# Prompt attention of a hybrid decoder trunk: ScalarE exponentiates the next pair before any copy, and VectorE copies each pair's first transposed set

## Chip, core and metric

The kernel runs on one core of a Trainium2 chip. Its engines work side by side, each in the order of its own queue: TensorE (PE; PEld is its weight load), VectorE (DVE), ScalarE (ACT), GpSimd (POOL) and SyncE (SP), which starts transfers. They wait for each other on semaphores. The metric is the time of one execution on the device in microseconds (us), lower is better.

## The reference

The program is one inference step of a two-layer trunk. Layer 0 mixes tokens by sparse attention and by an RWKV recurrence, layer 1 by gated linear attention; a feed-forward block follows each. 1024 prompt tokens and 8 x 8 sample tokens go through it. The change lies in the prompt's sparse attention alone. For each block of 128 queries it computes three softmaxes per head, over selected, windowed and compressed keys, and adds their gated products with the values:

```python
s = jnp.einsum('bqgrn,bngd->...')            # scores of each branch, masked
p = masked_softmax(s, mask)                  # exp(s - max) / sum
...
o = g[..., 0:1] * o_cmp + g[..., 1:2] * o_slc + g[..., 2:3] * o_win
```

With 1024 tokens there are 16 blocks of 64 keys and 16 are selected, so the selected branch is plain causal attention. The window branch sees 512 tokens back. The compressed branch has 63 keys.

## The kernel before

`nsa_prompt` goes through 64 **pairs** y = (t, r, part). t is the query block (0 to 7), r one of four head positions, and a pair covers the two key groups (gr 0 and 1) at once. Part 0 is the selected branch, with t + 1 key blocks of 128, so 128 to 1024 scores per query. Part 1 is the window branch with at most five key blocks (128 to 640 scores) plus the 63 compressed keys. The pairs alternate: part 0, part 1, part 0 and so on. `size(y)` is the number of 128-wide blocks, and the two groups together have twice as many to transpose. They are transposed in **sets** of up to four blocks (`steps`), each set into one of two PSUM banks (4 and 5 in turn). `of_pair[y]` lists a pair's sets: one set for t = 0 and for the first pair kind of t = 1, two or three in the middle, four for part 0 of t = 6 and 7, three for part 1 from t = 3 on. There are 160 sets in all.

What each engine does, in its written order:

- **TensorE**: `scores(y+1)` (L962, masks L967, compressed keys L971 and L973) into banks 0 to 3, which waits until both exponentials of pair y are through (`expd`). Then `turn` (L986) of sets 0 and 1 of pair y, then `values(y-1)` (L1001), then `turn` of the other sets of y. A set's transposes wait until the set two before it has left its bank (`moved`).
- **ScalarE**: `move` of set 0 of pair y (L1043, PSUM to SBUF, 128x512 or 128x256), `exponent(y+1, 0)` (L1031, for part 1 also L1033), `move` of set 1, `exponent(y+1, 1)`, then `move` of the sets that are left.
- **VectorE**: `weights` of both groups of y (L1081, L1084, L1087: one over the sum, times the gate), once per t a `store` of four copies (L1095, for pairs 9, 17, ... 57), then `maxima(y+1)` of both groups (L1070, for part 1 also L1072), which wait for `scored`.

The loop that repeats is therefore: scores on TensorE, maximum on VectorE, two exponentials on ScalarE, next scores.

The semaphore `moved` counts the sets that ScalarE has copied, in order. SyncE loads the caches for the sample part meanwhile; GpSimd clears two small areas once.

Of the kernel before, what the change touches and what calls it, by code (L numbers as in the profile page):

```python
# [22 lines left out]
P = 128  # L23
# [867 lines left out]
def nsa_prompt(g, d):  # L891
    nc = g.nc
    pairs = [(t, r, part) for t in range(8) for r in range(4) for part in range(2)]
# [4 lines left out]
    def size(y):  # L898
        t, r, part = pairs[y]
        return len(keys(t, part)) + part  # L900

    steps = [(y, a, min(4, 2 * size(y) - a)) for y in range(len(pairs)) for a in range(0, 2 * size(y), 4)]
    of_pair = [[x for x, s in enumerate(steps) if s[0] == y] for y in range(len(pairs))]
    with ExitStack() as ctx:
        sem = lambda s: ctx.enter_context(nc.semaphore("na_" + s))
        sb = lambda s, shape, dt=F32: ctx.enter_context(nc.sbuf_tensor("na_" + s, shape, dt))
# [2 lines left out]
        probT = [idle[:, 3584:5632].rearrange("p (s n) -> p s n", n=P), idle[:, 5632:7168].rearrange("p (s n) -> p s n", n=P)]  # L909
# [3 lines left out]
        masks = sb("masks", [P, 3, P], BF16)  # L913
        cmpmask = sb("cmpmask", [P, 8, NCMP], BF16)
        scored, maxed, expd, scaled = sem("scored"), sem("maxed"), sem("expd"), sem("scaled")
        turned, moved = sem("turned"), sem("moved")
        masks_ready, blank, summed, stored = sem("masks_ready"), sem("blank"), sem("summed"), sem("stored")
        block = ctx.enter_context(nc.Block())
        ident, causal, window = (masks[:, x, :] for x in range(3))
# [20 lines left out]
        @block.gpsimd  # L940
        def _(pool):
            for x in range(2):
                pool.memset(prob[1][:, x, 640 + NCMP:768], 0.0).then_inc(blank, 1)

        @block.tensor
        def _(pe):
            def scores(y):
                t, r, part = pairs[y]
                if y >= 1:
                    pe.wait_ge(expd, 2 * y)  # L950
                ks = keys(t, part)
                lo, n = ks[0] * P, len(ks) * P
                over = {len(ks) - 1: causal}
                if part == 1 and t >= 4:
                    over[0] = window
                f = [slice(64 * gr, 64 * gr + 64) for gr in range(2)]
                q = [g.qT[f[gr], r, t * P:t * P + P] for gr in range(2)]
                for a in range(0, n, 512):
                    m = min(512, n - a)
                    inside = [j for j in over if a <= j * P < a + m]  # L960
                    for gr in range(2):
                        mm = pe.matmul(g.ps[:, 2 * gr + a // 512, 0:m], q[gr], g.kT[f[gr], 1 + part, lo + a:lo + a + m], start=True, stop=not inside)  # L962
                for a in range(0, n, 512):
                    inside = [j for j in over if a <= j * P < a + min(512, n - a)]
                    for j in inside:
                        for gr in range(2):
                            mm = pe.matmul(g.ps[:, 2 * gr + a // 512, j * P - a:j * P - a + P], ident, over[j], start=False, stop=(j == inside[-1]))  # L967
                if part == 1:
                    out = [g.ps[:, 2 * gr + 1, 256:256 + NCMP] for gr in range(2)]
                    for gr in range(2):  # L970
                        pe.matmul(out[gr], q[gr], g.kcT[f[gr], 8, :], start=True, stop=False, skip_group_check=True)  # L971
                    for gr in range(2):
                        mm = pe.matmul(out[gr], ident, cmpmask[:, t, :], start=False, stop=True, skip_group_check=True)  # L973
                mm.then_inc(scored, 1)

            def turn(x):
                y, a, n = steps[x]
                t, r, part = pairs[y]
                m = size(y)
                pe.wait_ge(scaled, 2 * y + (a + n - 1) // m + 1)  # L980
                if x >= 2:
                    pe.wait_ge(moved, x - 1)
                for j in range(a, a + n):
                    gr, s = divmod(j, m)
                    at = 640 if part == 1 and s == m - 1 else s * P
                    mm = pe.transpose(g.ps[:, 4 + x % 2, (j - a) * P:(j - a) * P + P], prob[part][:, gr, at:at + P], g.ident)  # L986
                mm.then_inc(turned, 1)

            def values(y):
                t, r, part = pairs[y]  # L990
                n = size(y)
                pe.wait_ge(moved, of_pair[y][-1] + 1)
                if r == 0 and part == 0 and t >= 2:
                    pe.wait_ge(stored, t - 1)
                for s in range(n):
                    for gr in range(2):
                        if part == 1 and s == n - 1:
                            v = g.vc[:, 8, gr, :]
                        else:
                            v = g.vtok[:, keys(t, part)[s], (1 + part) * P + 64 * gr:(1 + part) * P + 64 * gr + 64]  # L1000
                        mm = pe.matmul(g.ps[64 * gr:64 * gr + 64, 6 + t % 2, r * P:r * P + P], v, probT[part][:, gr * n + s, :],  # L1001
                                       start=(part == 0 and s == 0), stop=(part == 1 and s == n - 1))
                mm.then_inc(summed, 1)

            pe.wait_ge(masks_ready, 1)
            scores(0)
            for y in range(len(pairs)):
                if y + 1 < len(pairs):
                    scores(y + 1)
                xs = of_pair[y]  # L1010
                for x in xs[0:2]:
                    turn(x)
                if y >= 1:
                    values(y - 1)
                for x in xs[2:]:
                    turn(x)
            values(len(pairs) - 1)

        @block.scalar
        def _(act):  # L1020
            def exponent(y, gr):
                t, r, part = pairs[y]
                i = 2 * y + gr
                n = len(keys(t, part)) * P
                b = 2 * gr
                act.wait_ge(maxed, i + 1)
                if y >= 2:
                    act.wait_ge(turned, of_pair[y - 2][-1] + 1)
                x = prob[part][:, gr, :]
                s = g.ps[:, b:b + 2, :].rearrange("p a n -> p (a n)")[:, 0:n]  # L1030
                a = act.activation(x[:, 0:n], s, ACT.Exp, bias=top[:, i % 4, 0:1], accum_out=total[:, i % 4, 0:1])  # L1031
                if part == 1:
                    a = act.activation(x[:, 640:640 + NCMP], g.ps[:, b + 1, 256:256 + NCMP], ACT.Exp, bias=top[:, i % 4, 1:2],  # L1033
                                       accum_out=total[:, i % 4, 1:2])
                a.then_inc(expd, 1)

            def move(x):
                y, a, n = steps[x]
                part = pairs[y][2]
                act.wait_ge(turned, x + 1)  # L1040
                if y >= 2:
                    act.wait_ge(summed, y - 1)
                act.activation(probT[part][:, a:a + n, :], g.ps[:, 4 + x % 2, 0:n * P].rearrange("p (a b) -> p a b", b=P), ACT.Copy)\  # L1043
                   .then_inc(moved, 1)

            act.wait_ge(blank, 2)
            exponent(0, 0)
            exponent(0, 1)
            for y in range(len(pairs)):
                xs = of_pair[y]  # L1050
                for gr in range(2):
                    for x in xs[gr:gr + 1]:
                        move(x)
                    if y + 1 < len(pairs):
                        exponent(y + 1, gr)
                for x in xs[2:]:
                    move(x)

        @block.vector
        def _(dve):  # L1060
# [14 lines left out]
            def weights(y, gr):  # L1075
# [11 lines left out]
                    m = dve.tensor_scalar(c, c, weight[:, i % 4, 1:2], gate(0), ALU.mult, ALU.mult)  # L1087
                m.then_inc(scaled, 1)

            def store(t):  # L1090
                dve.wait_ge(summed, 8 * t + 8)
                for gr in range(2):
                    for par in range(2):
                        of = g.ps[64 * gr:64 * gr + 64, 6 + t % 2, :].rearrange("p (c r b) -> p c r b", r=2, b=P)[:, :, par, :]
                        m = dve.tensor_copy(g.act[64 * par:64 * par + 64, 2 * gr:2 * gr + 2, t * P:t * P + P], of)  # L1095
                m.then_inc(stored, 1)
# [10 lines left out]
            for y in range(len(pairs)):  # L1107
                for gr in range(2):
                    weights(y, gr)
                if y % 8 == 1 and y > 8:  # L1110
                    store(y // 8 - 1)
                if y + 1 < len(pairs):
                    for gr in range(2):
                        maxima(y + 1, gr)
# [1638 lines left out]
```

## Time and profile before

| | |
|---|---|
| median of 3 runs | 4171.99 us (4170.81 to 4173.69) |
| the profiled execution's own time | 4163.56 us |
| its span | 4161.9 us |
| busy in the span: PE / DVE / ACT / POOL | 90% / 35% / 19% / 13% |
| TensorE's granted clock, mean of the span | 0.928 |
| the prompt attention | from 1176 to 1516 us of the span, 340 us |

The span is the time from the first to the last recorded instruction. In the rows further down a timeline row has the start, the length, the engine, the line, the operation with output and input, the number of instructions merged into it, and in square brackets how long the engine had been idle before and what ended that. Merged rows overlap a little, because an engine can begin an instruction shortly before the one ahead of it has ended.

### The profile page before, as it was taken

How to read it: one execution, taken by the hardware profiler on the slowest of the kernel's cores; microseconds unless marked ns; L12 is line 12 of the kernel's file. 1: busy time of each engine (PE TensorE's matmuls, PEld its weight loads, DVE VectorE, ACT ScalarE, POOL GpSimd, SP SyncE). 2: the span in 40 equal slices, each digit the busy share in tenths (PEclk: the TensorE clock that was granted, in tenths of full speed). 3: DMA queues.
4: the chain of work that ended last, by engine and by line, in shares of the span. 5: the costliest groups of instructions: out<-in, count | busy, mean ns of one | idle time of the engine just before them, and what ended most of it. 6: DMA issues, size and time to landing. Idle time of an engine off the chain costs nothing. (4 is left out here: it accounts for less than half of the span.)

```text
span 4161.9 us, 62269 instructions
## 1 busy us (share of the span) xinstructions
PE 3737.7 (90%) x26087; PEld 3159.1 (76%) x26087; DVE 1467.3 (35%) x2652; ACT 795.6 (19%) x1415; POOL 533.4 (13%) x356
## 2 busy tenths in 40 slices
PE   6698988889787865999999998999995999999996
PEld 4466676765445644999999995677674999999996
DVE  2334535333246654332223233113313332322322
ACT  1121111101035632311111112212210321111110
POOL 0000000000400001422212220000000422222221
PEclk9799998889879987999999999999995999999998
DMA  2000000010420012111111102001102111111102
GB/s 92 13 12 12 12 18 11 7 75 23 110 70 1 1 69 88 48 53 33 54 36 45 41 30 102 30 33 36 60 25 116 59 47 46 52 33 46 51 30 98
DMA packets 76592, 189.20 MB, mean 45 GB/s; under 512 B 30932, under 2 KB 45204, under 8 KB 73380
## 3 DMA queue, kind: packets, MB, share of 16 engines
q1 hardware_dynamic: 63588, 157.97, 11.3%
q0 software_dynamic: 8448, 27.27, 2.1%
q8 instruction: 151, 2.47, 0.2%
q10 hardware_dynamic: 4352, 1.05, 0.2%
q14 instruction: 53, 0.43, 0.0%
HBM read 161.34 MB, written 29.04 MB: 46 GB/s over the span
## 5 line engine op out<-in xcount | busy, mean ns | idle before, releaser
L224 PE MATMUL ps<-ff_x,ff_wh 128*128 128x384 f32 (+1 forms) x3960 | 774.9, 328 | 0.0
L224 PEld LDWEIGHTS ps<-ff_x,ff_wh 128*128 128x128 f32 x3960 | 668.8, 188 | 0.8
L224 PE MATMUL ps<-ff_x,ff_wl 128*128 128x384 f32 (+1 forms) x2112 | 465.5, 328 | 0.0
L224 PEld LDWEIGHTS ps<-ff_x,ff_wl 128*128 128x128 f32 x2112 | 360.8, 188 | 0.0
L519 DVE TENSOR_TENSOR resid<-resid,ps 128x384 f32 (+1 forms) x240 | 113.2, 527 | 383.8 <-PE ps L224 383.8
L2343 PE MATMUL ps<-act,gl_w 128*128 128x384 f32 (+1 forms) x768 | 245.6, 481 | 0.0
L224 PE MATMUL ps<-ff_hh,ff_dh 128*128 128x384 f32 (+1 forms) x1056 | 233.1, 328 | 4.6 <-DVE ff_hl L511 4.6
L224 PE MATMUL ps<-ff_hh,ff_dl 128*128 128x384 f32 (+1 forms) x1056 | 232.7, 328 | 0.0
L224 PE MATMUL ps<-ff_hl,ff_dh 128*128 128x384 f32 (+1 forms) x1056 | 232.7, 328 | 0.0
L2343 PEld LDWEIGHTS ps<-act,gl_w 128*128 128x128 f32 x768 | 148.5, 195 | 91.1 <-issue 9.5
L1657 PE MATMUL ps<-rw_up,rw_low 64*64 64x128 f32 (+1 forms) x1632 | 147.5, 271 | 46.3 <-DVE rw_tri L2029 31.3
L506 DVE TENSOR_TENSOR ff_prod<-ff_silu,ps 128x384 f32<-128x384 f32 x132 | 62.3, 527 | 349.6 <-PE ps L224 349.6
L224 PEld LDWEIGHTS ps<-ff_hh,ff_dh 128*128 128x128 f32 x1056 | 180.1, 188 | 5.8 <-DVE ff_hl L511 5.8
L224 PEld LDWEIGHTS ps<-ff_hl,ff_dh 128*128 128x128 f32 x1056 | 180.4, 188 | 0.0
L224 PEld LDWEIGHTS ps<-ff_hh,ff_dl 128*128 128x128 f32 x1056 | 180.3, 188 | 0.0
L287 POOL TENSOR_TENSOR ff_wl<-ff_w,ff_wh 128x1024 fp32r<-128x1024 f32 x44 | 111.7, 2540 | 500.4 <-ACT ff_wh L407 500.4
L499 DVE TENSOR_TENSOR ff_silu<-ff_stats,ps 128x384 f32<-128x384 f32 x132 | 62.3, 527 | 302.7 <-PE ps L224 302.2
L295 POOL TENSOR_TENSOR ff_dl<-ff_wd,ff_dh 128x512 fp32r<-128x512 f32 (+1 forms) x80 | 111.7, 1401 | 410.8 <-ACT ff_dh L415 410.8
L1721 PE MATMUL ps<-act,rw_w 128*128 128x384 f32 (+1 forms) x432 | 163.2, 511 | 0.0
L595 PE MATMUL ps<-np_w,act 128*128 128x512 f32 (+5 forms) x432 | 159.7, 529 | 0.9 <-DVE resid L670 0.9
L1657 PEld LDWEIGHTS ps<-rw_up,rw_low 64*64 64x64 f32 x1632 | 110.7, 143 | 55.7 <-DVE rw_tri L2029 33.7
L431 ACT ACTIVATE ff_silu<-ff_silu 128x1088 f32<-128x1088 f32 x44 | 49.0, 1115 | 512.7 <-DVE ff_silu L499 512.7
(549 smaller groups left out, 6143.1 us busy)
## 6 DMA issues: line engine op xcount, KB each, us to landing
ff_w<-in_wg SPq DMA_DIRECT2D x44, 512.0 KB, 3.5
ff_w<-in_wu SPq DMA_DIRECT2D x44, 512.0 KB, 3.5
ff_wd<-in_wd POOLq DMA_DIRECT2D x48, 256.0 KB, 3.0
ff_wd<-in_wd POOLq DMA_DIRECT2D x32, 320.0 KB, 3.3
ns_past<-in_cache_slc SPq DMA_DIRECT2D x64, 128.0 KB, 2.1
rw_w<-in_w_rwkv SPq DMA_DIRECT2D x14, 512.0 KB, 3.5
np_w<-in_w_nsa SPq DMA_DIRECT2D x8, 652.0 KB, 7.9
resid<-in_x SPq DMA_DIRECT2D x1, 4352.0 KB
```

The source lines that it names most:

```text
L224: mm = pe.matmul(g.ps[:, bank + c, 0:n], w[:, k, :], x[:, o:o + n], start=(first and i == 0), stop=(last and i == 2))
L287: pool.tensor_tensor(wl[0][:, :, :], w[0][:, :, :], wh[0][:, :, :].bitcast(F32), ALU.subtract).then_inc(s.gate_lo, 1)
L295: pool.tensor_tensor(dl[t][:, 0:nf, :], wd[t][:, 0:nf, :], dh[t][:, 0:nf, :].bitcast(F32), ALU.subtract).then_inc(s.down_lo, 1)
L431: act.activation(silu[:, :], silu[:, :], ACT.Silu).then_inc(s.silu_done, 1)
L499: m = dve.tensor_tensor(silu[:, o:o + n], rs[:, o:o + n], g.ps[:, c, 0:n], ALU.mult)
L506: m = dve.tensor_tensor(prod[:, o:o + n], silu[:, o:o + n], g.ps[:, 3 + c, 0:n], ALU.mult)
L519: m = dve.tensor_tensor(r, r, g.ps[:, 3 * t + c, 0:n], ALU.add)
L595: mm = pe.matmul(g.ps[0:R, b + j, 0:n], x, w[:, k, o:o + n], start=(k == 0), stop=(k == KT - 1))
L1657: mm = pe.matmul(g.ps[h, 5, P * c + 64 * x0:P * c + 64 * x1], low, up, start=True, stop=True)
L1721: mm = pe.matmul(g.ps[:, bank(j, name), 0:m], b.w[n % 2][:, k, :], g.act[:, k, o:o + m], start=(k == 0), stop=(k == KT - 1))
L2343: mm = pe.matmul(out[:, 0:n], w[:, k, :], g.act[:, k, o:o + n], start=(k == 0), stop=(k == KT - 1))
```

## The change

Three things change together. ScalarE runs `exponent(y+1, 0)` and `exponent(y+1, 1)` back to back before any copy of pair y, and then copies only the sets from the second on. VectorE copies each pair's first set, in a new `move(y)` between `weights(y, 1)` and `store`/`maxima(y+1)`. The semaphore `moved` is split in two, `moved_d` for VectorE's copies and `moved_a` for ScalarE's, and TensorE waits for whichever belongs to the set, for both before `values`.

```diff
+    later = [x for xs in of_pair for x in xs[1:]]
...
+        def moved(eng, x):
+            if x == of_pair[steps[x][0]][0]:
+                eng.wait_ge(moved_d, steps[x][0] + 1)
+            else:
+                eng.wait_ge(moved_a, later.index(x) + 1)
...
                 if x >= 2:
-                    pe.wait_ge(moved, x - 1)
+                    moved(pe, x - 2)
...
-                pe.wait_ge(moved, of_pair[y][-1] + 1)
+                moved(pe, of_pair[y][0])
+                if len(of_pair[y]) > 1:
+                    moved(pe, of_pair[y][-1])
...
             for y in range(len(pairs)):
-                xs = of_pair[y]
-                for gr in range(2):
-                    for x in xs[gr:gr + 1]:
-                        move(x)
-                    if y + 1 < len(pairs):
+                if y + 1 < len(pairs):
+                    for gr in range(2):
                         exponent(y + 1, gr)
-                for x in xs[2:]:
+                for x in of_pair[y][1:]:
                     move(x)
...
+            def move(y):
+                x = of_pair[y][0]
+                n, part = steps[x][2], pairs[y][2]
+                dve.wait_ge(turned, x + 1)
+                if y >= 2:
+                    dve.wait_ge(summed, y - 1)
+                dve.tensor_copy(probT[part][:, 0:n, :], g.ps[:, 4 + x % 2, 0:n * P].rearrange("p (a b) -> p a b", b=P)).then_inc(moved_d, 1)
...
                 for gr in range(2):
                     weights(y, gr)
+                move(y)
                 if y % 8 == 1 and y > 8:
                     store(y // 8 - 1)
```

VectorE at t = 6, before. `resid<-resid` rows are the weights of a pair of part 1, the reductions are the maxima of the next pair (part 0, 896 wide):

```order
L1081 RECIPROCAL na_weight<-na_total 128x2 [waits na_expd]
L1084 TENSOR_SCALAR resid<-resid,na_weight,gates 128x640
L1087 TENSOR_SCALAR resid<-resid,na_weight,gates 128x63
L1070 TENSOR_REDUCE na_top<-ps 128x1 [waits na_expd,na_scored] x2
L1081 RECIPROCAL na_weight<-na_total 128x1 [waits na_expd]
```

The same place in the changed kernel:

```order
L1087 RECIPROCAL na_weight<-na_total 128x2 [waits na_expd]
L1090 TENSOR_SCALAR resid<-resid,na_weight,gates 128x640
L1093 TENSOR_SCALAR resid<-resid,na_weight,gates 128x63
L1102 COPY resid<-ps 128x512 [waits na_summed,na_turned]
L1076 TENSOR_REDUCE na_top<-ps 128x1 [waits na_expd,na_scored] x2
L1087 RECIPROCAL na_weight<-na_total 128x1 [waits na_expd]
```

One copy, with a wait for the transposes (`na_turned`), now stands between the weights and the maxima.

ScalarE at t = 6, before. The 896-wide exponentials belong to a pair of part 0, the 640-wide ones with 63 behind them to the pair of part 1 that follows; `resid<-ps` are the copies:

```order
L1043 ACTIVATE resid<-ps 128x512 [waits na_summed,na_turned]
L1031 ACTIVATE resid,na_total<-ps,na_top 128x896 [waits na_turned,na_maxed]
L1043 ACTIVATE resid<-ps 128x512 [waits na_summed,na_turned]
L1031 ACTIVATE resid,na_total<-ps,na_top 128x896 [waits na_turned,na_maxed]
L1043 ACTIVATE resid<-ps 128x512 [waits na_summed,na_turned] x2
L1031 ACTIVATE resid,na_total<-ps,na_top 128x640 [waits na_turned,na_maxed]
L1033 ACTIVATE resid,na_total<-ps,na_top 128x63
```

The same place in the changed kernel:

```order
L1040 ACTIVATE resid,na_total<-ps,na_top 128x896 [waits na_turned,na_maxed] x2
L1052 ACTIVATE resid<-ps 128x512 [waits na_summed,na_turned] x2
L1040 ACTIVATE resid,na_total<-ps,na_top 128x640 [waits na_turned,na_maxed]
L1042 ACTIVATE resid,na_total<-ps,na_top 128x63
L1040 ACTIVATE resid,na_total<-ps,na_top 128x640 [waits na_turned,na_maxed]
```

The two exponentials stand together; the first copy is gone from ScalarE and the second has moved behind them. TensorE's instructions keep their order, only the semaphores that they wait for are others.

## Rows read from the trace of the kernel before

**Rows 1.** Busy time by stretch: whole stage, with instructions, clock, DMA share, GB/s.

```profile
core 0: us, PE busy (x) PEld busy (x) DVE busy (x) ACT busy (x) POOL busy (x), PEclk, DMA share, GB/s
1176.00:1516.00 340.00, 273.92 (x2512) 189.24 (x2512) 211.56 (x549) 189.63 (x545) 0.00 (x0) 0.91 0.07 20
```

**Rows 2.** Waits of that stage: who waited for whom, total, times, longest.

```profile
ACT resid L1043 <- PE ps L986: 139.0, 65, 3.4
DVE na_top L1070 <- PE ps L973: 40.9, 32, 1.8
```

**Rows 3.** Timeline at t = 6: scoring, maximum, exponentials of one pair of part 0.

```profile
1445.65 0.89 ACT L1043 ACTIVATE resid<-ps 128x512 f32<-128x512 f32 x2
...
1445.84 1.77 PE L962 MATMUL ps<-kT,qT 64*128 64x512 f32 x8 [0.57 <-ACT resid L1033]
...
1447.66 1.04 PE L986 MATMUL ps<-const,resid 128*128 128x128 f32 x8
1447.87 2.09 DVE L1070 TENSOR_REDUCE na_top<-ps 128x1 f32<-128x896 f32 x2 [0.97 <-PE ps L967]
1448.31 0.60 ACT L1043 ACTIVATE resid<-ps 128x512 f32<-128x512 f32 x1 [1.77 <-PE ps L986]
...
1448.99 1.01 ACT L1031 ACTIVATE resid<-ps,na_top 128x896 f32<-128x896 f32 x1
...
1449.99 0.59 ACT L1043 ACTIVATE resid<-ps 128x512 f32<-128x512 f32 x1
...
1450.46 1.01 ACT L1031 ACTIVATE resid<-ps,na_top 128x896 f32<-128x896 f32 x1
...
1451.62 1.35 PE L962 MATMUL ps<-kT,qT 64*128 64x512 f32 x8 [0.65 <-ACT resid L1031]
```

**Rows 4.** Timeline at t = 1: maximum, copies and exponentials, 256 wide.

```profile
1235.70 0.76 DVE L1070 TENSOR_REDUCE na_top<-ps 128x1 f32<-128x256 f32 x2
1236.38 0.60 ACT L1043 ACTIVATE resid<-ps 128x512 f32<-128x512 f32 x1 [1.69 <-PE ps L986]
...
1236.87 0.47 ACT L1031 ACTIVATE resid<-ps,na_top 128x256 f32<-128x256 f32 x1
...
1237.32 0.38 ACT L1043 ACTIVATE resid<-ps 128x256 f32<-128x256 f32 x1
...
1237.59 0.48 ACT L1031 ACTIVATE resid<-ps,na_top 128x256 f32<-128x256 f32 x1
```

**Rows 5.** Groups by line and shape: busy us, mean ns, idle before.

```profile
L2047 DVE COPY rw_wg<-ps 128x512 f32<-128x512 f32 x16 | 11.1, 691 | 11.0 <-PE ps L1652 11.0
L1070 DVE TENSOR_REDUCE na_top<-ps 128x1 f32<-128x1024 f32 x8 | 9.4, 1219 | 3.6 <-PE ps L967 3.5
L1070 DVE TENSOR_REDUCE na_top<-ps 128x1 f32<-128x128 f32 x16 | 4.2, 285 | 6.7 <-PE ps L973 5.2 <-PE ps L967 1.5
L1072 DVE TENSOR_REDUCE na_top<-ps 128x1 f32<-128x63 f32 x64 | 13.6, 212 | 0.0
```

**Rows 6.** Timeline at t = 3: a pair with the store, and later pairs.

```profile
1288.35 1.13 PE L962 MATMUL ps<-kT,qT 64*128 64x512 f32 x4 [1.64 <-ACT resid L1033]
...
1289.26 1.72 DVE L1095 COPY act<-ps 64x256 f32<-64x256 f32 x4
...
1293.72 1.30 PE L962 MATMUL ps<-kT,qT 64*128 64x512 f32 x4 [1.75 <-ACT resid L1031]
...
1300.20 1.13 PE L962 MATMUL ps<-kT,qT 64*128 64x512 f32 x4 [0.98 <-ACT resid L1033]
...
1304.50 1.13 PE L962 MATMUL ps<-kT,qT 64*128 64x512 f32 x4 [0.68 <-ACT resid L1031]
...
1309.95 1.13 PE L962 MATMUL ps<-kT,qT 64*128 64x512 f32 x4 [1.42 <-ACT resid L1033]
...
1314.26 1.13 PE L962 MATMUL ps<-kT,qT 64*128 64x512 f32 x4 [0.69 <-ACT resid L1031]
```

**Rows 7.** The clock behind that pair, and at an earlier gap.

```profile
1295.00:1296.00 1.00, 1.00 (x10) 0.69 (x9) 0.00 (x0) 0.00 (x0) 0.00 (x0) 0.50 0.00 0
...
1255.78 0.92 PE L962 MATMUL ps<-kT,qT 64*128 64x384 f32 x4 [2.13 <-ACT resid L1031]
```

More of the change, by code:

```diff
@@ L915, in nsa_prompt @@
         scored, maxed, expd, scaled = sem("scored"), sem("maxed"), sem("expd"), sem("scaled")
-        turned, moved = sem("turned"), sem("moved")
+        turned, moved_d, moved_a = sem("turned"), sem("moved_d"), sem("moved_a")
         masks_ready, blank, summed, stored = sem("masks_ready"), sem("blank"), sem("summed"), sem("stored")
@@ L1043, in move @@
                 act.activation(probT[part][:, a:a + n, :], g.ps[:, 4 + x % 2, 0:n * P].rearrange("p (a b) -> p a b", b=P), ACT.Copy)\
-                   .then_inc(moved, 1)
+                   .then_inc(moved_a, 1)
             act.wait_ge(blank, 2)
```

## The prediction, made before the changed kernel ran

> **What bounds the kernel now.** I read the page's summary first: TensorE is busy 90% of the span, so elsewhere nothing that this change touches could matter. The change lies in one stage, so I went to the busy time by stretch. In its 340 us [rows 1] TensorE is busy 273.92 us at a mean clock of 0.91, VectorE 211.56 and ScalarE 189.63. No engine is full. Three engines at 56 to 81% mean a loop of waits, so next come the waits: ScalarE's copies wait 139.0 us for transposes, and VectorE's maxima 40.9 us for scores of part 1 alone [rows 2]. The timeline of one pair shows the loop [rows 3]. Scores start at 1445.84. The first maximum starts at 1447.87, when they are done, and needs about 1.09 us (half of the 2.09 that both take, a little overlap added). The first exponential starts at 1448.99, the second at 1450.46, and the next scores at 1451.62. What takes time there is scores 2.03, maximum 1.12, and 2.63 from the first exponential to the next scores, in sum 5.78 us. The copy of set 0 (1448.31 to 1448.91) ends before the maximum is ready and costs nothing. The copy of set 1 lies between the exponentials and costs 0.47: 1450.46 less 1449.99.
>
> At narrow pairs it is another wait that ends last [rows 4]. The maximum starts at 1235.70 and takes 0.42, but ScalarE is with the copy of set 0 from 1236.38 and exponentiates from 1236.87: there the copy sets the start. The 256-wide copy between the exponentials costs 0.27 (1237.59 less 1237.32).
>
> **What the change takes off.** Set 1 leaves the space between the exponentials: 0.48 for four blocks, 0.27 for two, nothing where there is only one set. Set 0 leaves ScalarE ahead of the first exponential, which frees 0.49 (1236.87 less 1236.38) at narrow pairs and nothing at wide ones.
>
> **What it adds on the path.** VectorE's queue is strict, and its new copy stands ahead of the maxima. That copy waits for the transposes of set 0, and TensorE does these behind the scores. So the maximum, which today starts with the end of the scores, now starts after transposes and copy. ScalarE's copy starts 0.44 after the maximum (1448.31 less 1447.87 in [rows 3]), and VectorE could start its own at that moment. The copy is not in this stage today. The nearest row is VectorE's copy of 128x512 from PSUM in another stage, 691 ns [rows 5]; less some 0.08 that the next instruction overlaps (two 1.09 maxima in 2.09), it holds the maximum back by 0.61. The lower bound is ScalarE's 0.49 for the same tile, the upper one the full 0.69; I take 0.61, since engine, shape and memory agree with the row.
>
> The Trainium skill (VectorE: DVE Perf Modes, section The DRAIN you can't avoid) says that the next VectorE operation cannot issue until the pipeline is empty. By that rule the copy would hold the maxima back by its full length and the sum would be 5 us higher. The trace shows the overlap of two maxima in [rows 3], so I go by it.
>
> **The pair, step by step.** Wide pairs, where the maximum ends last today: 0.45 + 0.61 more in front of it, 0.48 less between the exponentials, so +0.58 each. Narrower ones, where the copy ends last today: the first exponential now waits for transposes, copy and maximum instead of transposes and copy. That adds the maximum M, 0.04 for the signal and 0.12 for the slower copy, and takes away set 1. M grows evenly from 0.285 us at 128 to 1.219 at 1024, and part 1 has 0.13 more for its 63 columns (212 ns less the overlap) [rows 5]. Over the 63 steps from one pair to the next, grouped by t of the pair whose sets are moved, four steps score part 1 and four part 0, the last of these of the next t:
>
> - t = 0 (one set, nothing saved): 4 x 0.52 + 3 x 0.44 + 0.58 = 4.0
> - t = 1: 4 x 0.71 + 3 x 0.32 + 0.45 = 4.2
> - t = 2: 4 x 0.59 + 3 x 0.23 + 0.37 = 3.4
> - t = 3: 4 x 0.50 + 3 x 0.37 + 0.50 = 3.6
> - t = 4: 4 x 0.58 + 3 x 0.50 + 0.58 = 4.4
> - t = 5 and 6: 8 x 0.58 each = 9.3; t = 7: 7 x 0.58 = 4.1
>
> In sum **33 us**.
>
> **The fourth set.** Part 0 of t = 6 and 7 has four sets. TensorE's transposes of set 3 wait for set 1 to leave its bank, and they stand ahead of the next scores. Today set 1 leaves between the exponentials and nothing waits. Now it leaves behind both. ScalarE can start a copy 0.19 before the scores would start (1445.65 against 1445.84 in [rows 3]) and needs 0.60, so set 3 starts 0.46 late. Transposing takes 0.13 a block (8 in 1.04), two blocks at t = 6 and four at t = 7. Next scores are late by 0.73 and by 0.99, four times each: **+7 us**. What could cover this is the time in which TensorE has nothing else, but it has done its values by then.
>
> **The store.** Seven pairs have four copies of 1.72 in front of the maxima on VectorE, 1.75 with the hand-over [rows 6]. Today they run while TensorE still scores. That step lasts 5.37 at t = 3 (1288.35 to 1293.72) against 4.31 without a store (1309.95 to 1314.26), so 1.07 is exposed. Now the store starts after the copy, so after the scores, and is exposed whole: +0.68 more. The same difference of starts for the seven stores, the first at t = 1 and the last at t = 7, gives 5.4 us exposed of 12.3 in all, so **+7 us**.
>
> **The clock.** After TensorE had been idle for 1.75 us before 1293.72 and for 2.13 before 1255.78, its granted clock fell to 0.50, the 1.2 GHz level [rows 6, 7]; after 1.64 before 1288.35 it stayed at 2.4. The step in the fall lasted 6.48 (1293.72 to 1300.20) against 5.45 (1304.50 to 1309.95): 1.03 dearer. Gaps grow by what the sum gives. The four stores that do not lose the clock today get gaps of over 2.6, and of the steps with 1.4 to 1.65 today some eight reach 2. I take eight more falls at 0.8, **+6 us**; none and thirty are the ends, 0 to 25.
>
> Everything else costs nothing visible: two waits in place of one ahead of 64 `values`, no DMA moved, SP's and POOL's queues untouched. VectorE has 40 us more of work in 340 with 128 free, ScalarE as much less.
>
> **Sum.** 33 + 7 + 7 + 6 = 53 us on a span of 4161.9, whose own time of 4163.56 is 8 below the median of 4171.99. On that median: **4225 us**, +1.3%.
>
> **Rivals.**
> *The loop is held by ScalarE's work.* If the transposes of set 0 were done by the time that the scores end, VectorE's copy would fit into the 56 us in which it waits for scores today, and the loop would lose its copies between the exponentials: about 52 x 0.47, less than 25 us, 4172 - 20 = 4152. For it: ScalarE's copies do lie between exponentials. Against: TensorE transposes after scoring, in both orders, so the copy cannot start before. It decides where the copy ends before the scores do: set 0 would have to be transposed some 1.05 us (0.44 + 0.61) earlier than it is.
> *Delay and relief cancel.* If VectorE's copy started at once with the maxima or were as short as 0.3, the wide pairs would be near zero: 4172 within 8. Against: 691 ns, and a strict queue.
> *Less than I count.* No more falls of the clock, stall of the fourth set hidden, copy as short as ScalarE's: 33 - 6 + 7 = 34, so 4206.
> *The clock stays low.* If most steps of t = 1 to 5 lose the clock, 25 to 30 falls at 0.8 to 1.03 come instead of 8: 4172 + 47 + 27 = 4246. For it: gaps become 1.9 to 2.2 there. Against: at the wide pairs the gap is only 0.35 to 0.9 and grows to 1.4.
> The Trainium skill (TensorE: Matmul & The Clock Gate, section A second HAM failure mode: psum-queue depth-cycling) describes a kernel whose short idle spells between groups of matmuls send the clock down and up again; that is this rival, and the trace shows it twice already.
>
> **How the numbers follow.** Forecast (4212 to 4238) 0.57, clock stays low (4238 to 4270) 0.19, less than I count (4185 to 4212) 0.16, cancel 0.04, ScalarE's work 0.04. The range from 4198 to 4256 leaves out the two small rivals and some of the tails, about 0.2. A measurement of this kernel can tell 0.2%, 8 us, from no change: faster by more 0.04, within 0.04, slower 0.92.
>
> **What would show it.** Right: the first maximum of a wide pair starts about 1.05 after the end of the scores, ScalarE's two exponentials touch, VectorE's copy takes 0.69; the step of [rows 3] grows from 5.78 to about 6.4; ahead of the scores behind part 0 of t = 7 TensorE waits for ScalarE's copy; the store pairs start their maxima after 1.75 more; the stage lasts about 393 us. Wrong: maxima that start with the end of the scores (then the first rival), steps that grow by under 0.3, or a mean clock in the stage under 0.85, which would mean the last rival.

## The result and the profile after

The changed kernel is slower: 4245.18 us median of four runs (4244.05 to 4258.96) against 4172.84 for the kernel before. The ratio is 1.018, with a 95% interval of 1.0158 to 1.0202. The profiled execution took 4244.05 us, its span is 4242.4 us. The stage from the first scores to the last store now lasts 406.6 us (1182.23 to 1588.87) instead of 339.3 (1176.60 to 1515.85), so 67.4 us of the growth lie in it. It starts 5.6 us later than in the profile of before and the rest behind it takes 7.5 us longer. Nothing in those parts was changed, and over the profiles of this study the start of the stage lies between 1174.9 and 1193.6 us and the rest behind it lasts 2646.1 to 2656.8 (2646.1 in the profile of before, 2653.5 now), so these 13 us count as variation between executions. The two medians differ by 72.3.

The busy time by stretch answers to [rows 1]. TensorE's granted clock in the stage fell from 0.91 to 0.84:

```profile
core 0: us, PE busy (x) PEld busy (x) DVE busy (x) ACT busy (x) POOL busy (x), PEclk, DMA share, GB/s
1182.00:1588.00 406.00, 299.94 (x2512) 203.84 (x2512) 246.06 (x608) 158.38 (x481) 0.00 (x0) 0.84 0.06 17
```

The waits of the stage (who, for whom, total us, times, longest) answer to [rows 2]:

```profile
ACT resid L1040 <- DVE na_top L1078: 119.6, 32, 5.5
DVE resid L1102 <- PE ps L993: 119.2, 64, 4.4
ACT resid L1040 <- DVE na_top L1076: 117.9, 31, 7.0
...
PE ps L993 <- ACT resid L1052: 16.5, 9, 2.0
...
DVE na_top L1076 <- PE ps L974: 0.7, 1, 0.7
```

The wait for the transposes has moved with the copy, from ScalarE (139.0) to VectorE (119.2, in all 64 pairs). Every first exponential but one now waits for a maximum, 237.5 us in all where it was 5.9. VectorE's wait for scores is gone because the copy's wait stands ahead of it. New is TensorE's own wait for ScalarE's copies, 16.5 us in nine places: the fourth sets and the last pair.

The timeline of the same pair as in [rows 3] (t = 6, r = 3, part 0), now from 1500.35 to 1506.69:

```profile
1499.26 1.58 ACT L1052 ACTIVATE resid<-ps 128x512 f32<-128x512 f32 x3
1500.01 0.41 PE L993 MATMUL ps<-const,resid 128*128 128x128 f32 x2 [2.02 <-ACT resid L1052]
1500.35 1.77 PE L969 MATMUL ps<-kT,qT 64*128 64x512 f32 x8
...
1502.18 1.04 PE L993 MATMUL ps<-const,resid 128*128 128x128 f32 x8
1502.82 0.69 DVE L1102 COPY resid<-ps 128x512 f32<-128x512 f32 x1 [2.33 <-PE ps L993]
...
1503.43 2.08 DVE L1076 TENSOR_REDUCE na_top<-ps 128x1 f32<-128x896 f32 x2
1504.55 1.01 ACT L1040 ACTIVATE resid<-ps,na_top 128x896 f32<-128x896 f32 x1 [3.71 <-DVE na_top L1076]
...
1505.55 1.01 ACT L1040 ACTIVATE resid<-ps,na_top 128x896 f32<-128x896 f32 x1
1506.54 1.07 ACT L1052 ACTIVATE resid<-ps 128x512 f32<-128x512 f32 x2
1506.69 1.35 PE L969 MATMUL ps<-kT,qT 64*128 64x512 f32 x8 [1.21 <-ACT resid L1040]
```

Count from the scores' start. The maxima began 2.03 behind it, now 3.08 (1503.43 less 1500.35): 0.44 for the transposes and 0.61 for the copy (1503.43 less 1502.82). The exponentials touch (1504.55, 1505.55), which gives back 0.47. The step is 6.34 us, was 5.78. The first two rows show the fourth set: TensorE had been idle for 2.02 us, transposes two blocks only after ScalarE's copy, and only then scores.

### The profile page after: what moved, and what is told of

Its sections match the earlier page's. It is cut to its first block and busy times, and to the rows that moved or that the text cites. A ratio compares the mean times of both kernels' runs of the same rounds, so it can differ in the third digit from the quotient of the medians.

```text
span 4242.4 us, 62315 instructions
## 1 busy us (share of the span) xinstructions
PE 3774.9 (89%) x26087; PEld 3182.4 (75%) x26087; DVE 1503.7 (35%) x2716; ACT 764.7 (18%) x1351; POOL 532.5 (13%) x356
## 3 DMA queue, kind: packets, MB, share of 16 engines
q10 hardware_dynamic: 4352, 1.05, 0.2%
## 5 line engine op out<-in xcount | busy, mean ns | idle before, releaser
L969 PE MATMUL ps<-kT,qT 64*128 64x512 f32 (+3 forms) x384 | 90.9, 586 | 89.6 <-ACT resid L1040 51.0
```

## Where the 67 us are

I compared the start of each group of scores with the same one of before. That gives 62 steps. Steps of the same shape at the full clock agree to 0.02 us, so a surplus over its kind can be told from the step's own growth:

| term | predicted | measured |
|---|---|---|
| every pair, t = 0 to 7 (t = 7: seven steps predicted, six measured) | 4.0, 4.2, 3.4, 3.6, 4.4, 4.6, 4.6, 4.1 | 3.9, 4.1, 3.2, 3.5, 4.3, 4.6, 4.6, 3.6 |
| the same in sum | 33 | 31.8 (62 of 63 steps) |
| fourth set | 7 for eight pairs, 5.9 for seven | 7.1 (0.92 at t = 6, 1.13 at t = 7; seven of eight) |
| store | 7 | 6.9 (in the two that also lost the clock, split by their kind) |
| clock | 6 | 18.5 |
| last scores to the end of the stage | 1.6 (the eighth fourth set and the 63rd step, inside the 7 and the 33) | 3.1, of it 1.5 at the full clock (run 1) |

Without the clock the terms add up to 47.3 us (31.8 + 7.1 + 6.9 + 1.5) where 47 were predicted. Between the last scores and the end of the stage the mean clock is 0.90; in run 1 below, with 1.00, that stretch is 1.6 us shorter, so the clock took about 20 us in all.

The clock's surplus in the 62 steps sits in fourteen of them. The largest is the step behind the store of t = 5. Busy time by stretch, that step and a later step of the same shape (which does the same 55 matmuls):

```profile
core 0: us, PE busy (x) PEld busy (x) DVE busy (x) ACT busy (x) POOL busy (x), PEclk, DMA share, GB/s
1420.31:1429.04 8.73, 7.99 (x55) 5.68 (x55) 4.25 (x12) 3.23 (x11) 0.00 (x0) 0.64 0.00 0
1434.82:1441.43 6.61, 5.16 (x55) 3.83 (x55) 4.25 (x12) 3.23 (x11) 0.00 (x0) 1.00 0.01 2
```

VectorE and ScalarE do the same in both. Only TensorE differs, 7.99 busy against 5.16, at a clock of 0.64 against 1.00, and the step is 2.12 us longer. Ahead of it TensorE had been idle for 2.83 us, where it was 1.43 before the change:

```profile
1420.31 2.50 PE L969 MATMUL ps<-kT,qT 64*128 64x512 f32 x8 [2.83 <-ACT resid L1040]
```

## Experiments

Each run is compared with runs of the kernel before on the same chip, whose medians were 4174.8 to 4175.1 us; for the changed kernel itself it was 4172.84, so a difference between it and a run is uncertain by some 2 us. The diffs are against the changed kernel unless said otherwise.

**Run 1: the store behind the maxima.**

```diff
                 move(y)
-                if y % 8 == 1 and y > 8:
-                    store(y // 8 - 1)
                 if y + 1 < len(pairs):
                     for gr in range(2):
                         maxima(y + 1, gr)
+                if y % 8 == 1 and y > 8:
+                    store(y // 8 - 1)
```

> The changed kernel with VectorE's four store copies behind the next maxima instead of ahead of them. Queue theory (VectorE's maxima are late by whatever stands ahead of them): the seven store steps lose their whole 1.75 us, 12 us, and some of the clock falls behind them, 3 to 8 us: 4225 to 4232 against 4245 for the changed kernel. Rival (the slowdown is in the engines' speed, not in the order): no change, 4245.

Measured 4215.04 us (ratio 1.0097, 1.0080 to 1.0114), 30 less than the changed kernel and more than expected. At t = 5 the store step is now 0.36 *shorter* than before the change, where it was 1.40 longer: 1.76 us, one store. The step behind it, 2.71 us longer in the changed kernel, is 0.58 longer, as its full-clock siblings are, and its clock is 1.00 where it was 0.64:

```profile
1403.75:1410.35 6.60, 5.16 (x54) 3.82 (x54) 5.54 (x15) 3.22 (x11) 0.00 (x0) 1.00 0.00 0
```

In the two profiles, whose own times differ by 24.3 us (4244.05 and 4219.80), the 62 steps are 46.3 us longer than before against 64.3. So 18 us can be placed: the stores, and fewer or other falls. The rest of the 30 us is not placed.

**Run 2: the copy of the first set behind the maxima.**

```diff
                 for gr in range(2):
                     weights(y, gr)
-                move(y)
                 if y % 8 == 1 and y > 8:
                     store(y // 8 - 1)
                 if y + 1 < len(pairs):
                     for gr in range(2):
                         maxima(y + 1, gr)
+                move(y)
```

> The changed kernel with VectorE's copy of the first set behind the next maxima, all else the same. Queue theory: the maxima start with the end of the scores again, each step loses 0.3 to 0.5 us against the kernel before (the copy between the exponentials is gone), at t = 0 to 3 up to 0.7, and only the pairs with four sets stay slower, by 0.25 to 0.5: 4147, clearly faster than before. Rival (VectorE's copy from PSUM disturbs the others, or the back-to-back exponentials bring nothing): 4172 or more.

Measured 4146.78 us (0.9936, 0.9920 to 0.9953): the position of one copy in VectorE's queue is worth 98 us. Timeline of the same pair:

```profile
1420.41 1.77 PE L969 MATMUL ps<-kT,qT 64*128 64x512 f32 x8
...
1422.44 2.09 DVE L1076 TENSOR_REDUCE na_top<-ps 128x1 f32<-128x896 f32 x2 [1.86 <-PE ps L974]
...
1424.44 0.68 DVE L1102 COPY resid<-ps 128x512 f32<-128x512 f32 x1
1424.57 1.01 ACT L1040 ACTIVATE resid<-ps,na_top 128x896 f32<-128x896 f32 x1
...
1425.27 0.63 PE L993 MATMUL ps<-const,resid 128*128 128x128 f32 x4 [0.31 <-DVE resid L1102]
1425.56 1.08 ACT L1052 ACTIVATE resid<-ps 128x512 f32<-128x512 f32 x2
1425.83 0.70 PE L969 MATMUL ps<-kT,qT 64*128 64x512 f32 x2
```

The maxima start 2.03 behind the scores again, and the step is 5.42 instead of 5.78. It is not the full 0.48 shorter; TensorE's third set now waits 0.31 for VectorE's late copy, which fits, though no run takes that wait away. The copy itself takes as long as in the changed kernel. So neither the copy's length nor its engine made the changed kernel slow, but what stood behind it. Both four-set kinds stay slower, by 0.43 and 0.65.

**Run 3: the second set back between the exponentials.**

```diff
+                xs = of_pair[y]
                 if y + 1 < len(pairs):
-                    for gr in range(2):
-                        exponent(y + 1, gr)
-                for x in of_pair[y][1:]:
+                    exponent(y + 1, 0)
+                for x in xs[1:2]:
+                    move(x)
+                if y + 1 < len(pairs):
+                    exponent(y + 1, 1)
+                for x in xs[2:]:
                     move(x)
```

> The changed kernel with ScalarE's copy of the second set back between the two exponentials. Queue theory: 47 steps pay 0.48 (0.27 where the copy has two blocks) again, 23 us, and the eight pairs with four sets lose their stall of 0.9 to 1.1, 8 us: 4259 or so. Rival (the second exponential waits for the second maximum anyway, so the copy's place is free): 4237, faster than the changed kernel by the stall alone.

Measured 4255.11 us (1.0201, 1.0184 to 1.0218), 10 slower than the changed kernel where 14 were expected. Wide steps are 1.08 longer than before instead of 0.59, which is 0.49 for one copy:

```profile
1512.38 1.77 PE L969 MATMUL ps<-kT,qT 64*128 64x512 f32 x8 [0.57 <-ACT resid L1042]
...
1516.58 1.01 ACT L1040 ACTIVATE resid<-ps,na_top 128x896 f32<-128x896 f32 x1 [3.48 <-DVE na_top L1080]
...
1517.58 0.59 ACT L1052 ACTIVATE resid<-ps 128x512 f32<-128x512 f32 x1
...
1518.06 1.01 ACT L1040 ACTIVATE resid<-ps,na_top 128x896 f32<-128x896 f32 x1
...
1519.21 1.13 PE L969 MATMUL ps<-kT,qT 64*128 64x512 f32 x4 [1.69 <-ACT resid L1040]
```

Of the four-set steps, three at t = 6 are 1.06 or 1.07 longer than before instead of 1.50: the stall is gone and the copy is paid again. The fourth, behind the store, and the three of t = 7 also ran at a granted clock of 0.78 to 0.80 (1.9 to 2.6 longer than before), so at t = 7 the stall's going is not seen by itself. For wide pairs both parts of the reordering of ScalarE do what the prediction said: the early exponential gives back 0.49, the fourth set costs 0.92 at t = 6. Their sum is a gain, so the order of ScalarE helps and the place on VectorE harms.

**Run 4: the wait alone.** Against the kernel before:

```diff
                 if y + 1 < len(pairs):
+                    dve.wait_ge(turned, of_pair[y][0] + 1)
                     for gr in range(2):
                         maxima(y + 1, gr)
```

> The kernel before, with nothing added but VectorE waiting for the transposes of the first set before its maxima. It measures the wait without the copy. Queue theory: +0.45 us in wide steps, 0 to 0.3 in narrow ones, some 16 us in all and 2 to 4 more for the clock: 4188 to 4192. Rival (only the copy costs, the wait for the transposes is hidden): 4173 to 4177.

Measured 4191.83 us (1.0045, 1.0027 to 1.0062). Without any copy on VectorE, waiting for the transposes costs 0.43 to 0.48 in the steps of t = 5 to 7, 0.24 to 0.48 at t = 3 and 4 and up to 0.25 before that, where the clock did not change as well. In the seven steps with a store it costs nothing (at most 0.01), because the store stands ahead of the maxima there already. Over the 62 steps it is 17.4 us. Its timeline shows VectorE and ScalarE released together:

```profile
1462.88 0.60 ACT L1043 ACTIVATE resid<-ps 128x512 f32<-128x512 f32 x1 [1.77 <-PE ps L986]
1462.88 2.09 DVE L1070 TENSOR_REDUCE na_top<-ps 128x1 f32<-128x896 f32 x2 [1.42 <-PE ps L986]
```

Runs 3 and 4 together give the copy's own price, 1.08 less 0.47: 0.61, the value that the prediction took from another stage's row.

**Run 5: filling TensorE's gaps.** Four transposes of the identity, whose results nobody reads, ahead of the next scores. Against the changed kernel:

```diff
                 for x in xs[2:]:
                     turn(x)
+                t = y // 8
+                if t == 0 or y % 8 >= 2:
+                    if t >= 1:
+                        pe.wait_ge(stored, t)
+                    for j in range(4):
+                        pe.transpose(g.ps[:, 6 + (t + 1) % 2, 0:P], g.ident, g.ident)
```

> The changed kernel with four extra transposes of the identity (results unused, into the idle one of the two output banks) on TensorE ahead of the next scores, in all pairs of t = 0 and in pairs 2 to 7 of every later t. They do nothing but shorten TensorE's idle time by 0.53 us a pair at the full clock. Clock theory: the falls that do not follow a store go, some 8 of the 18 us that the steps show above the undisturbed ones: 4233 to 4240. Rival (the dear steps have another cause): no fewer dear steps, and the extra work costs, 4245 to 4260.

Measured 4234.92 us (1.0148, 1.0131 to 1.0165): more work, 10 us less time. Four of its five runs lie between 4229.2 and 4235.3 and the fifth at 4255.6, those of the changed kernel between 4243.7 and 4259.0, so the gain is likely but the two intervals touch. Its profile was of the slowest of its five runs (4255.61), so it cannot place the gain; what it shows is that two steps of t = 1 which had been 2.08 and 2.07 longer than before are 0.70 and 1.01 longer, that the falls behind stores stay, and that at t = 6 and 7 the filling found no gap and cost. The filling shortens the idle time and adds work at once, so it cannot tell which of the two the clock follows, and this run is weak evidence for the size.

**Run 6: ScalarE's order alone.** Against the kernel before:

```diff
                 xs = of_pair[y]
-                for gr in range(2):
-                    for x in xs[gr:gr + 1]:
-                        move(x)
-                    if y + 1 < len(pairs):
+                if y + 1 < len(pairs):
+                    for gr in range(2):
                         exponent(y + 1, gr)
-                for x in xs[2:]:
+                for x in xs:
                     move(x)
```

> The kernel before with only ScalarE's order changed: both exponentials first, then all the pair's copies, the first set's too; VectorE as before. Queue theory: up to t = 3 the steps are 0.3 to 1.0 us shorter, some 19 us; from t = 4 on TensorE's third set waits for the first copy behind both exponentials, which costs 1.0 us against the 0.48 saved, four sets 1.3 to 1.5, some 18 us: near 4172 in all, 4162 to 4182. Rival (ScalarE's order alone is what made the changed kernel slow): 4200 or more.

Measured 4169.07 us (0.9987, 0.9978 to 0.9997), 6 us less than the kernel before and, as expected, near a draw of two halves. In its profile the steps of t = 0 to 3 are 16.2 us shorter in sum, those of t = 4 to 7 18.2 longer. Why, at t = 5: TensorE waits for the first set's copy, which stands behind both exponentials:

```profile
1361.44 1.08 ACT L1043 ACTIVATE resid<-ps 128x512 f32<-128x512 f32 x2
1362.17 0.63 PE L986 MATMUL ps<-const,resid 128*128 128x128 f32 x4 [1.41 <-ACT resid L1043]
1362.73 1.35 PE L962 MATMUL ps<-kT,qT 64*128 64x512 f32 x8
```

So a second engine for the first set is of use; the question is only where in its queue.

**Run 7: both moved late, four-set pairs as before.** VectorE does weights, maxima, copy, store; ScalarE keeps the second set's copy between the exponentials where a pair has four sets:

```diff
+                xs = of_pair[y]
+                early = 1 if len(xs) == 4 else 0
                 if y + 1 < len(pairs):
-                    for gr in range(2):
-                        exponent(y + 1, gr)
-                for x in of_pair[y][1:]:
+                    exponent(y + 1, 0)
+                for x in xs[1:1 + early]:
+                    move(x)
+                if y + 1 < len(pairs):
+                    exponent(y + 1, 1)
+                for x in xs[1 + early:]:
                     move(x)
...
-                move(y)
-                if y % 8 == 1 and y > 8:
-                    store(y // 8 - 1)
                 if y + 1 < len(pairs):
                     for gr in range(2):
                         maxima(y + 1, gr)
+                move(y)
+                if y % 8 == 1 and y > 8:
+                    store(y // 8 - 1)
```

> VectorE: weights, maxima of the next pair, copy of the first set, store. ScalarE: both exponentials together, except that pairs with four sets have the second set's copy between them. Queue theory: the run with the late copy alone gave 4147; the four-set pairs lose their 0.43 to 0.64 (4 us), the stores their exposed 5 us less what they then hold up in the weights: 4138 to 4143. Rival (store behind the copy delays the weights by as much): 4147 or more.

Measured 4143.31 us (0.9935, 0.9919 to 0.9952). Its 62 steps are 32.7 us shorter than before, those of run 2 were 26.2. The medians of the two runs are too close to rank them. Four-set steps are back at their old length (0.00 instead of 0.43 and 0.65), except the ones behind a store, which are 0.62 longer at t = 6 and 0.76 at t = 7. What the store's new place gives depends on t. At t = 5 its step is 1.20 shorter than before where it was 0.26 shorter in run 2, and the step behind it loses 0.49 of that. At t = 6 and 7 the store's step is as in run 2 (1.06 and 0.92 shorter, 1.05 and 0.92 there), so nothing was left to gain, and the step behind it pays. There the rival was right: a store behind the copy holds up the next weights.

**Run 8: the same with filled gaps**, the edit of run 5.

> The run before this one plus the four extra transposes on TensorE as in the other filled run. Clock theory: idle gaps shrink further, the clock may rise in t = 0 or 1 where it is at 1.2 GHz for some 50 us; each pair there is 0.8 to 1.4 us dearer than at 2.4 GHz: 4125 to 4138. Rival (gaps are already short enough there and the clock stays low for another reason): 4140 to 4155, the extra work showing where steps have no slack.

Measured 4151.25 us (0.9952, 0.9936 to 0.9968), a miss for the number that the clock theory gave and within the rival's 4140 to 4155. It is 8 us above run 7, with intervals that overlap. The clock did what the theory said, against the rival, whose other half, that the extra work shows where steps have no slack, came true. Busy time of the first 54 us of the stage, run 7 and then run 8:

```profile
1176.00:1230.00 54.00, 44.04 (x296) 27.89 (x294) 38.17 (x138) 19.35 (x91) 0.23 (x2) 0.65 0.40 119
```

```profile
1176.00:1230.00 54.00, 43.47 (x365) 28.58 (x365) 39.74 (x145) 20.04 (x93) 0.23 (x2) 0.91 0.41 119
```

The granted clock rose from 0.65 to 0.91. In the nine profiles without filling the first 54 us of the stage have 0.52 to 0.65. But only 2.4 us came of it in the steps of t = 0 and 1; the loop there runs through VectorE and ScalarE too, which would explain it. From t = 2 on the filling stood in the way where there was no gap left: in the profiles it cost 6.2 us from t = 4 on, and at t = 2 and 3 run 8 is 3.3 longer, 1.4 of it in a step that lost the clock (0.75).

**Run 9: the changed kernel once more**, unaltered, one execution with a profile.

> The changed kernel once more, unaltered, to see which of its dear steps return in a second profile. Steps without a fall of the clock must repeat to 0.02 us: 0.59 and 0.48 more than before at t = 4, 1.50 at the four-set steps of t = 6, 1.71 at those of t = 7. Clock theory: the surplus of the other steps (18.5 us in the first profile) comes again at 12 to 25 us, partly in other places, always with granted clock below 1. Rival (the surplus is a wait of the new order): the same steps with the same surplus at full clock.

4243.7 us. Undisturbed steps repeat to 0.02 us (0.60 and 0.48 at t = 4, 1.51 and 1.73 at the four-set pairs). The 62 steps are 67.2 us longer than before against 64.3 in the first profile. Taking off the 45.8 of the other terms leaves 21.4 for the clock, 18.5 then. Some falls came in the same place (behind the store of t = 5: 2.12 against 2.71), others not: a step of t = 1 is 0.32 longer than before where it had been 1.11, two of t = 2 are 1.47 and 1.82 longer where they had been 0.21 and 0.35. Every step with over 0.3 us of surplus has a granted clock of 0.50 to 0.83, which leaves no room for the rival. The other terms are the order's doing, the places of this one depend on the execution.

**Run 10: run 7 with filled gaps up to t = 2 only.** Against run 8:

```diff
-                if t == 0 or y % 8 >= 2:
+                if t == 0 or t <= 2 and y % 8 >= 2:
```

> The run with late copy, late store and the fourth-set exception, plus the four extra transposes only up to t = 2. Clock theory: the steps of t = 0 to 2 gain 2 to 5 us from a clock that rises earlier, and the later steps are as without filling: 4138 to 4142 against 4143. Rival (the earlier rise was chance): 4143 to 4148.

Measured 4140.65 us (0.9919, 0.9903 to 0.9936), the lowest median of the study and 34 us below the kernel before. Its first 54 us ran at 0.87:

```profile
1176.00:1230.00 54.00, 44.18 (x358) 28.98 (x356) 39.42 (x144) 19.82 (x92) 0.23 (x2) 0.87 0.40 119
```

Against run 7 its 62 steps are 1.3 us shorter and its median 2.7; the two intervals overlap, so the filling is not shown to be a gain. The order of run 7 is.

## The prediction, step by step

The direction and the queue's part were right and the clock's part was too small. The measured 4245 lies inside the stated range of 4198 to 4256 but above the likeliest case (4212 to 4238), in the interval of the rival in which the clock stays low (4238 to 4270). That this rival's worked-out time was 4246 is luck. It counted 25 to 30 falls at 0.8 to 1.03, 27 us; the profile has fourteen steps dearer by 1.3 on average, 18.5 us, and 1.6 at the end, and the two medians differ by 5 us more than the stage grew.

- **What bounds the stage.** Right. The loop of scores, maximum, exponentials, scores ran as described, and every first exponential but one now waits for its maximum.
- **Transposes and copy ahead of the maxima.** Right, 1.05 us in wide steps. Run 4 measures the wait as 0.47, the forecast had 0.44; runs 3 and 4 give 0.61 for the copy. The Trainium skill (VectorE: DVE Perf Modes, section The DRAIN you can't avoid) says that the next operation does not start until the pipeline is empty, and adds that a next operation that is not held starts earlier. The trace agrees with the addition, which the forecast had left out: the maxima start 0.61 us after the start of a copy of 0.69.
- **What comes back from ScalarE.** Right: 0.49 in run 3 against 0.48. Narrow pairs came out within 0.03 as well (0.51 and 0.43 at t = 0 against 0.52 and 0.44).
- **The fourth set.** Right in kind, a little low: 0.92 and 1.13 against 0.73 and 0.99. Its 0.46 also holds 0.05 more than the two rows give (0.60 less 0.19). The missing 0.14 to 0.19 would be the time from one engine to the next and the last transpose's end; that is argued, no run shows it.
- **The store.** Right, 6.9 against 7. Run 1 takes one store's 1.76 us out of its step.
- **The clock.** This step failed, in its size: I took eight more falls at 0.8 us, 6 us in all. In the two profiles the surplus of the 62 steps is 18.5 and 21.4 us. Three things were missing. First, the price: in the first profile the fourteen steps are 0.7 to 2.1 us dearer, 1.3 on average. I had priced a fall by a step of t = 3, in which a good part of the loss disappears into waiting. TensorE was busy there for 1.47 us more than in the step of the same shape, and the step was 1.03 longer. In the step behind the store of t = 6 it is busy for 1.51 more and the step is 1.51 longer, so nothing is hidden; steps at 0.79 to 0.84 are 1.3 to 1.7 dearer at t = 6 and 7. Second, the waits of the fourth sets are gaps of their own: three of the fourteen steps follow one of these gaps of 2.02 us, 4.5 us together. Third, the low clock at the start of the stage lasted longer. It rose between 1229 and 1230 in the profile of before and between 1259 and 1260 now, 53 and 77 us after the stage began, so that three steps of t = 1 which used to run at the full clock no longer did, 3.6 us.

The rows of the price, before (t = 3) and after (t = 6), each with its sibling at the full clock:

```profile
1293.72:1300.20 6.48, 5.50 (x40) 3.68 (x41) 3.19 (x10) 3.23 (x11) 0.00 (x0) 0.74 0.00 0
1304.50:1309.95 5.45, 4.03 (x40) 2.69 (x40) 3.19 (x10) 3.23 (x11) 0.00 (x0) 1.00 0.00 0
```

```profile
1477.43:1486.47 9.04, 7.02 (x56) 4.79 (x56) 5.15 (x13) 4.14 (x12) 0.00 (x0) 0.81 0.00 0
1492.82:1500.35 7.53, 5.51 (x56) 4.03 (x57) 5.16 (x13) 4.15 (x12) 0.00 (x0) 1.00 0.00 0
```

The rows of the late rise, before and after:

```profile
1229.00:1230.00 1.00, 1.00 (x9) 0.68 (x8) 0.12 (x1) 1.00 (x5) 0.00 (x0) 0.65 0.01 0
1230.00:1231.00 1.00, 0.41 (x6) 0.30 (x4) 0.77 (x4) 0.57 (x3) 0.00 (x0) 1.00 0.02 0
```

```profile
1258.00:1259.00 1.00, 1.00 (x12) 0.98 (x12) 1.00 (x3) 0.00 (x0) 0.00 (x0) 0.50 0.00 0
1259.00:1260.00 1.00, 0.38 (x4) 0.00 (x0) 0.55 (x3) 0.87 (x5) 0.00 (x0) 0.87 0.00 0
```

- **The signs that were named.** Those of the queue came true: maxima 1.05 later, touching exponentials, a copy of 0.69, a step of 6.34, TensorE's wait for ScalarE's copy, the store ahead of the maxima (1.76 in run 1). The stage's length did not: 406.6 us instead of about 393. And one sign of being wrong came true: a mean clock in the stage below 0.85 was to mean the last rival, and it is 0.84.
- **The other rivals.** "Delay and relief cancel" and "less than I count" fall with the copy's 0.69 us and the 47.3 us without the clock. The rival that ScalarE's work bounds the loop falls in this kernel, since the copy cannot start before the scores end, but its point was the better version: run 2 gets 4147 by letting the maxima past the copy, close to the 4152 that it gave.

What stays open is what brings the single falls. Behind the stores of t = 5, 6 and 7 TensorE idles for 2.8 to 3.1 us in the two profiles of the changed kernel, and all six times a lower clock follows (means of 0.64 to 0.82); in run 1 it idles there for 1.1 to 1.3 and the clock stays at 1.00 each time. That ties falls to the long gaps there. In between it is not settled: of gaps of 1.9 to 2.8 us some were followed by a fall and some, of the same length, were not. Nor is it shown whether the length of the gap or the amount of work around it decides, as the filling of runs 5, 8 and 10 changes both.

## What to carry to other kernels

Work that is moved to an idle engine is not free if it stands in that engine's queue ahead of the step that others wait for and waits itself for something later: ask of each moved instruction what is behind it, and put it behind the step on the loop. With the same copy ahead of the maxima the kernel was 72 us slower than before, with it behind them 28 us faster. When a change lengthens the gaps of TensorE, count the gaps that its new waits open too, and price a fall of the clock by how much of TensorE's extra busy time the step can hide where the fall will come: here 0.44 of 1.47 us at t = 3 and nothing of 1.51 at t = 6.

## Not expected

- Extra useless transposes made the changed kernel 10 us faster by the medians (4234.92 against 4245.18, intervals that touch), and in a stage with short gaps they raised the granted clock of its first 54 us from 0.65 to 0.91, worth only 2.4 us in the steps.
- Two executions of one kernel repeat its undisturbed steps to 0.02 us, while the clock's surplus falls in partly different steps: 18.5 and 21.4 us.
- Moving the store behind the copy as well (run 7) gained 0.5 us at t = 5 and nothing at t = 6 and 7, where the step behind it paid.
- ScalarE's copy and VectorE's maximum that wait for the same transposes start at the same recorded time, 1462.88 in run 4.
